# Residual stream kept as rows of tokens, with a row's sum from the residual addition and its sum of squares from ScalarE

### What is the reference?

```python
def _layer_norm(x, g, b):
    mu = jnp.mean(x, axis=-1, keepdims=True)
    xc = x - mu
    var = jnp.mean(xc * xc, axis=-1, keepdims=True)
    return xc * lax.rsqrt(var + LN_EPS) * g + b

for l in range(2):
    # layer 0: S5 state space || gMLP gating; layer 1: conformer convolution (31 taps, own layer norm)
    m = even_mixer(x) if l == 0 else odd_mixer(x)
    x = _layer_norm(ALPHA * x + m, ln_mix_g[l], ln_mix_b[l])
    gate = causal_dwconv(x @ w_gate[l], 3 taps) + b      # 1024 -> 2816
    h = (silu(gate) * (x @ w_up[l])) @ w_down[l]         # 2816 -> 1024
    x = _layer_norm(ALPHA * x + h, ln_ffn_g[l], ln_ffn_b[l])
```

### What does the change do?

`X32` becomes nine tiles `X32R` with 128 tokens on the partitions and 1024 channels along the free axis (the ninth holds the 16 sample tokens). In the output and down projections the activations are now the stationary operand and the weights the moving one, 512 channels wide. The residual addition leaves the sum of the row, ScalarE's Square the sum of squares; a few operations on one column follow, then two passes of VectorE over 1024 channels with gain and bias, which are loaded as rows into one buffer `GBT`. ScalarE casts the row to bf16, TensorE turns it by matmuls with the identity and ScalarE copies it to `XB`. Input and output rows go straight between memory and `X32R`. The token tiles of the first half become two of 512, those of the second 384, 384 and 272; the gate and up weights are used in groups of two units and then of one, where before they were three and then two; the odd mixer's own layer norm is finished for all tiles before its projection.

```diff
+    def act_row_sq(act, tag, i, n):
+        for h in range(2):
+            act.wait_ge(*S.res[tag, h])
+            act.activation(bank(("p", tag, h))[:n, :], X32R[i][:n, 512 * h:512 * h + 512], AF.Square, scale=1.0 / 32.0,
+                           accum_out=bn[:n, 2 + h:3 + h]).then_inc(*S.rsq(tag, h))
+    def dve_row_stats(dve, tag, i, n, src, wait_x):
+        for h in range(2):
+            dve.wait_ge(*S.proj[tag, h])
+            dve.scalar_tensor_tensor(x[:n, f], src(i)[:n, f], ALPHA, bank(("p", tag, h))[:n, :], ALU.mult, ALU.add,
+                                     accum_out=bn[:n, h:h + 1]).then_inc(*S.res(tag, h))
+    def dve_row_norm(dve, tag, i, n):
+        dve.reciprocal(bn[:n, 16:17], bn[:n, 15:16]).then_inc(*S.rrs(tag))
...
+        dve.scalar_tensor_tensor(x, x, bn[:n, 12:13], GBT[:n, 0, :], ALU.subtract, ALU.mult).then_inc(*S.rgain(tag))
+        dve.scalar_tensor_tensor(x, x, bn[:n, 16:17], GBT[:n, 1, :], ALU.mult, ALU.add).then_inc(*S.aff(tag))
+    def pe_project(pe, st, which, l, half, before=None):
+        for tag, i, c, n in tags:
+            for h in range(2):
+                bk = take_bank(pe, ("p", tag, h), "rsq", (tag, h))
+                half(bk[:n, :], h, i, c, n).then_inc(*S.proj(tag, h))
+            if (which, l) != ("ffn", 1) and i >= lag(which):        # lag is 2
+                pe_turn(pe, *[(t, c2, n2) for t, _, c2, n2 in tags][i - lag(which)])
+    def dve_project(dve, st, which, l, src, wait_x):
+        for tag, i, c, n in tags:
+            dve_row_stats(dve, tag, i, n, src, wait_x)
+            if i >= 1:
+                dve_row_norm(dve, t2, i2, n2)       # row i - 1
+            dve_row_var(dve, tag, i, n)             # four operations on one column
+    def act_project(act, st, which, l, before=None):
+        for tag, i, c, n in tags:
+            act_row_sq(act, tag, i, n)
+            act_root(act, tag, i, n)                # Sqrt on one column
+            if turned and i >= 1: act_cast(act, t2, i2, n2)     # row i - 1
+            if turned and i >= 2: act_turn(act, t2, c2, n2)     # row i - 2
-    UGROUPS = [[0, 1, 2], [3, 4], [5, 6], [7, 8], [9, 10]]
+    UGROUPS = [[0, 1], [2], [3], [4], [5], [6], [7], [8], [9], [10]]
-        return [(0, 344, 0), (344, 344, 1), (688, 336 + st * NS, 2)]
+        return [(0, 384, 0), (384, 384, 1), (768, 256 + NS, 2)] if st else [(0, 512, 0), (512, 512, 1)]
-            ins.then_inc(*S.dn_mm((st, "ffn", l, c0), m))
-        pe_project(pe, st, "ffn", l, block)
+                ins = pe.matmul(bk, HID[:, k, c:c + n], WDN[:, k, h * 512:(h + 1) * 512], start=k == 0,
+                                stop=k == NH - 1)
+    def sp_half_change(sp):
+        sp_load_x(sp, 1, 8)
+        sp.wait_ge(*S.up_mm[0, 1, NH - 1, LT0])
+        sp.dma_start(out=XB, in_=YMD).then_inc(*S.ym_in.dma(0))
+        for i in range(8):
+            sp_store_y(sp, 0, i)
+            if i == 7:
+                sp_gain(sp, (1, "mix", 0), (0, "ffn", 1))
+            if i:
+                sp.wait_ge(*S["ystored%d" % (i - 1)][0])
+                sp_load_x(sp, 1, i - 1)
-                pe_store_y(pe, 0, 0, 4)
-                pe_load_x(pe, 1, 0, 4)
-                pe_store_y(pe, 0, 4, 8)
-                pe_load_x(pe, 1, 4, 9)
-        pe_store_y(pe, 1, 0, 9)
```

More of the change, by code:

```diff
@@ L327, in build_program @@
     X32_W = G.w
-    X32 = G.take([128, 8, NCOL])
+    X32R = [G.take([128, 1024]) for _ in range(9)]
     XB_W = G.w
@@ L352, in build_program @@
     SGN = G.take([128, 8])
+    RBN = [G.take([128, 24]) for _ in range(2)]
     STG_W = G.w
+    GBT = G.take([128, 2, 1024])
     stg = [G.take([128, 1024]) for _ in range(2)]
[L355 to L358, removed]
+    XBT = G.take([128, 2, 512], BF16)
     STAGE = G.w
-    E_ = Region(STG_W + 7168)
+    E_ = Region(STG_W + 6144)
     COS8 = E_.take([128, 32, 128])
     SIN8 = E_.take([128, 32, 128])
+    BM_W = E_.w
     BM = E_.take([128, 32, 128], BF16)
@@ L388, in build_program @@
     SIGT = [W_.take([128, 512]) for _ in range(2)]
+    XST4 = W_.take([128, 1024], BF16)
+    AS = W_.take([NS, 512], BF16)
     assert W_.w <= XB_W
@@ L395, in build_program @@
     XST_W = V_.w
-    XST = [view(UT_W + 512 * i, [128, 1024], BF16) for i in range(4)] + [V_.take([128, 1024], BF16) for _ in range(2)]
-    assert V_.w <= STG_W + 7168
-    AS = view(XST_W, [NS, 512], BF16)
+    XST = [view(UT_W + 512 * i, [128, 1024], BF16) for i in range(4)] + [XST4]
+    assert V_.w <= STG_W + 6144
     M_ = Region(G32_W)
@@ L484, in build_program @@
     CFP = F_.take([128, NH, 2])
[L485 to L491, removed]
+    WDN = F_.take([128, NH, 1024], BF16)
+    XROWS = [view(STG_W + 6144 + 1024 * i, [128, 1024]) for i in range(8)]
+    assert STG_W + 6144 + 8192 <= BM_W
     O_ = Region(STAGE)
+    GB_W = O_.w
     GB = O_.take([128, 8, 30 + NCOL], BF16)
@@ L527, in e_tiles, with rows_of, row_covering @@
         return [(0, 512, 0), (512, 512, 1)] + ([(1024, NS, 2)] if st == 1 else [])
-    LAST = {st: tiles_of(st)[-1][0] for st in range(2)}
+    def rows_of(st):
+        return [(i, 128 * i, 128) for i in range(8)] + ([(8, 1024, NS)] if st else [])
+    ROW_LAST = {st: rows_of(st)[-1][0] for st in range(2)}
+    def row_covering(c0, n):
+        return (c0 + n - 1) // 128
     LT0 = tiles_of(0)[-1][2]
@@ L668, in plan_stats @@
     def plan_stats():
[L669 to L676, removed]
+        order = [(t[0], k) for st in range(2) for step in c_stats(st) for k, t in step]
         for i, item in enumerate(order):
@@ L762, in pe_project @@
[L762 to L809, removed]
-            for k in range(8):
-                dve_hat(dve, tag, n, k, X32[:, k, c0:c0 + n])
-                if k % 4 == 3:
-                    for j in range(k - 3, k + 1):
-                        dve_fin(dve, tag, n, j)
@@ L858, in wide_block @@
[L858 to L871 removed]
+        dve.tensor_tensor(x, x, ln_bufs(tag, n)[1], ALU.mult).then_inc(*S.hat(tag, k))
@@ new lines, in row_tags, with pe_turn @@
+    def row_tags(st, which, l):
+        return [((st, which, l, i), i, c, n) for (i, c, n) in rows_of(st)]
+    def pe_turn(pe, tag, c, n):
+        for h in range(2):
+            pe.wait_ge(*S.xbt[tag, h])
+            bk = take_bank(pe, ("xtr", tag, h), "xb", (tag, h))
+            for j in range(4):
+                ins = pe.matmul(bk[:, j * n:(j + 1) * n], XBT[:n, h, j * 128:(j + 1) * 128], identb[:n, :n],
+                                start=True, stop=True)
+            ins.then_inc(*S.xtr(tag, h))
@@ new lines, in act_root @@
+    def act_root(act, tag, i, n):
+        bn = RBN[i % 2]
+        act.wait_ge(*S.reps[tag])
+        act.activation(bn[:n, 15:16], bn[:n, 14:15], AF.Sqrt, scale=-1.0).then_inc(*S.rsd(tag))
+    def act_row_sq(act, tag, i, n):
+        bn = RBN[i % 2]
+        for h in range(2):
+            act.wait_ge(*S.res[tag, h])
+            act.activation(bank(("p", tag, h))[:n, :], X32R[i][:n, 512 * h:512 * h + 512], AF.Square, scale=1.0 / 32.0,
+                           accum_out=bn[:n, 2 + h:3 + h]).then_inc(*S.rsq(tag, h))
@@ new lines, in dve_row_stats @@
+    def dve_row_stats(dve, tag, i, n, src, wait_x):
+        bn = RBN[i % 2]
+        x = X32R[i]
+        if i >= 2:
+            dve.wait_ge(*S.aff[tag[:3] + (i - 2,)])
+        wait_x(i)
+        for h in range(2):
+            f = slice(512 * h, 512 * h + 512)
+            dve.wait_ge(*S.proj[tag, h])
+            dve.scalar_tensor_tensor(x[:n, f], src(i)[:n, f], ALPHA, bank(("p", tag, h))[:n, :], ALU.mult, ALU.add,
+                                     accum_out=bn[:n, h:h + 1]).then_inc(*S.res(tag, h))
@@ new lines, in lag @@
+    def lag(which):
+        return 2
+    def pe_project(pe, st, which, l, half, before=None):
+        tags = row_tags(st, which, l)
+        for tag, i, c, n in tags:
+            if before:
+                before(i)
+            for h in range(2):
+                bk = take_bank(pe, ("p", tag, h), "rsq", (tag, h))
+                half(bk[:n, :], h, i, c, n).then_inc(*S.proj(tag, h))
+            if (which, l) != ("ffn", 1) and i >= lag(which):
+                pe_turn(pe, *[(t, c2, n2) for t, _, c2, n2 in tags][i - lag(which)])
@@ new lines, in late_rows, with pe_late, act_late @@
+    def late_rows(st, which, l):
+        tags = row_tags(st, which, l)[-lag(which):]
+        return {2 * j + 1: t for j, t in enumerate(tags)}
+    def pe_late(pe, st, which, l, r):
+        if r in late_rows(st, which, l):
+            tag, i, c, n = late_rows(st, which, l)[r]
+            pe_turn(pe, tag, c, n)
+    def act_late(act, st, which, l, r):
+        late = late_rows(st, which, l)
+        if r in late:
+            tag, i, c, n = late[r]
+            act_turn(act, tag, c, n)
+            if r + 2 in late:
+                tag, i, c, n = late[r + 2]
+                act_cast(act, tag, i, n)
@@ new lines, in build_program, with plan_xbt, wide_half, half @@
+    XBT_BEFORE = {}
+    def plan_xbt():
+        was = None
+        for st in range(2):
```

(86 more changed lines are left out.)

402 lines of the change are left out of this document (150 added, 252 removed).

### What does the profiler show before the change?

One profiled execution on the slowest core, in us unless ns is written; L12 is line 12 of the kernel. 1 busy time (PEld: TensorE's weight loads), 2 busy tenths in 40 slices (PEclk: granted clock), 3 DMA queues, 4 the chain that ended last, 5 costly groups with the idle time before them and its releaser, 6 DMA issues.

```text
span 2024.7 us, 37186 instructions; the slowest of 8 cores (1965.1 to 2024.7 us)
## 1 busy us (share of the span) xinstructions
PE 1629.9 (80%) x11285; PEld 1046.8 (52%) x11285; DVE 1180.9 (58%) x2539; ACT 1006.7 (50%) x2511; POOL 66.6 (3%) x169
## 2 busy tenths in 40 slices
PE   3446765788999987668999977999888877996995
PEld 2324434555656654335666654666555433664664
DVE  7857176168653552587663548776264468764445
ACT  4332523476654432677663266665352377764433
POOL 2000000000010000000000000000000000000000
PEclk9777886699999999899999988999999887998998
DMA  8200212322566038222474142369606712347902
GB/s 152 31 12 1 32 30 45 99 50 44 94 109 118 1 65 187 48 42 44 77 141 86 48 169 45 64 127 106 77 1 151 162 54 44 62 70 73 85 5 85
DMA packets 55433, 148.51 MB, mean 73 GB/s; under 512 B 23611, under 2 KB 23739, under 8 KB 46825
## 3 DMA queue, kind: packets, MB, share of 16 engines
q0 software_dynamic: 16160, 93.89, 28.3%
q1 hardware_dynamic: 39081, 52.24, 11.3%
HBM read 223.47 MB, written 18.07 MB: 119 GB/s over the span
## 4 chain that ended last, share of the span: by engine, by line
PE 53%; DVE 19%; DMA 14%; issue 7%; ACT 4%; SPq 2%; DVEq 1%; ACTq 0%; POOLq 0%
PE bank L940 15%; PE bank L921 11%; PE bank L926 11%; DMA arena<-w_gu 8%; DVE arena L740 3%; DMA gsd<-arena 2%; PE bank L868 2%; DMA arena<-gsd 2%; DVE arena L742 2%; DVE arena L1967 2%; PE bank L1173 2%; PE bank L1149 1%; PE bank L1154 1%; DVE arena L793 1%; DVE arena L760 1%
## 5 line engine op out<-in xcount | busy, mean ns | idle before, releaser
L921 PE MATMUL bank<-arena 128*128 128x344 bf16 (+2 forms) x2112 | 358.0, 313 | 45.7 <-DMA arena<-w_gu 42.1
L926 PE MATMUL bank<-arena 128*128 128x344 bf16 (+2 forms) x2112 | 356.8, 312 | 11.3 <-DVE arena L1008 11.1
L940 PE MATMUL bank<-arena 128*128 128x344 bf16 (+2 forms) x2112 | 324.2, 310 | 10.1 <-issue 10.1
L921 PEld LDWEIGHTS bank<-arena 128*128 128x128 bf16 x2112 | 207.5, 99 | 155.4 <-issue 51.9
L926 PEld LDWEIGHTS bank<-arena 128*128 128x128 bf16 x2112 | 208.2, 99 | 117.9 <-issue 13.5
L940 PEld LDWEIGHTS bank<-arena 128*128 128x128 bf16 x2112 | 207.1, 98 | 112.4 <-issue 10.6
L1017 DVE SCALAR_TENSOR_TENSOR arena<-arena 128x344 f32<-128x344 f32 (+1 forms) x264 | 151.4, 573 | 181.4 <-ACT arena L984 181.2
L793 DVE SCALAR_TENSOR_TENSOR arena<-arena,bank 128x344 f32<-128x344 f32 (+2 forms) x192 | 97.3, 510 | 248.7 <-PE bank L940 204.5
L979 ACT COPY arena<-bank 128x344 f32<-128x344 f32 (+1 forms) x264 | 117.1, 444 | 234.8 <-PE bank L921 234.7
L708 ACT CAST arena<-arena 128x344 bf16<-128x344 f32 (+2 forms) x192 | 90.5, 472 | 238.0 <-DVE arena L793 226.5
L868 PE MATMUL bank<-arena 128*128 128x344 bf16 (+2 forms) x768 | 145.8, 334 | 36.4 <-ACT arena L1197 24.0
(11 more groups left out here) (242 smaller groups left out, 1908.4 us busy)
## 6 DMA issues: line engine op xcount, KB each, us to landing
arena<-w_gu POOLq DMA_DIRECT2D x44, 1024.0 KB, 10.0
arena<-w_dn POOLq DMA_DIRECT2D x32, 704.0 KB, 19.1
arena<-gsd SPq DMA_DIRECT2D x48, 263.0 KB, 11.2
arena<-xp SPq DMA_DIRECT2D x16, 512.0 KB, 12.1
arena<-w_inc POOLq DMA_DIRECT2D x8, 1024.0 KB, 21.9
yp<-arena SPq DMA_DIRECT2D x16, 512.0 KB, 3.4
gsd<-arena SPq DMA_DIRECT2D x16, 263.5 KB, 10.9
arena<-gsd SPq DMA_DIRECT2D x16, 262.8 KB, 12.4
```

The costliest lines, as they stand in the source:

```text
L921: ins = pe.matmul(gb[:, :n], sv[:, k, j * 128:(j + 1) * 128], XB[:, k, c0:c0 + n], start=k == 0, stop=k == 7)
L926: ins = pe.matmul(ub[:, :n], sv[:, k, 256 + j * 128:256 + (j + 1) * 128], XB[:, k, c0:c0 + n], start=k == 0, stop=k == 7)
L940: ins = pe.matmul(bk, WDN[:, m, k * 128:(k + 1) * 128], HID[:, k, c0:c0 + n], start=k == 0, stop=k == NH - 1)
```

### How long did it take before?

| what | value |
|---|---|
| median of three runs | 2025.19 us |
| profiled execution, span of the slowest core | 2024.7 us |
| TensorE matmuls busy | 1629.9 us (80%) |
| VectorE busy | 1180.9 us (58%) |
| ScalarE busy | 1006.7 us (50%) |
| chain that ended last | TensorE 53%, VectorE 19%, DMA 14%, issue 7%, ScalarE 4% |
| granted clock, mean of that core | 0.907 |
| last down-projection matmul ends | about 1991 us |

### What happened to the run time?

The edit saved 6.1% of the run time.

The changed kernel takes 1905.45 us (median; 2025.19 us before). The ratio is 0.9391, 95% interval 0.9338 to 0.9443: about 6% faster. The prediction was 1880 us, range 1830 to 1930. In its profiled execution the slowest core spans 1902.1 us.

The account below looks back on a forecast made before the run. TensorE was taken to bound gate, up and down stages, and to wait for VectorE and ScalarE around norms, change of halves and tail. Savings of 20, 30, 28, 38, 22 and 20 us, less 16, gave 142: 1883, rounded to 1880 us, range 1830 to 1930.

Parts of the forecast that it names:

- Waits for gate and up weights: Gate and up stages: using weights one unit at a time removes about 20 of 42 us of TensorE's waits for them.
- the premise that TensorE streams there almost without a gap: Gate, up and down stages: TensorE was taken to run nearly without idle time and to bound the time there.
- First projection stage: From the first projection matmul to steady feed-forward, 63 us before: eight rows of some 41 us replace it, 20 us off.
- convolution's norm and projection: First half, from the end of the convolution to full-speed feed-forward, 101 us before: 30 us off.
- their twin in the second half: Second half, the same norm and projection after the convolution: 28 us off.
- The row's price: Mixer projections: a row costs VectorE about 5 us in additions, two passes and small operations, against 3.5 us of TensorE.
- Change of halves: Between the halves, 87 us before: no transposes, one load of gain and bias, nine rows and a few us; 38 us off.
- Tail: From the last matmul to the end, 34 us before: shrinks to the last row's norm and store, 22 us off.
- Down stages: Removed sums pay for the turning, but the ninth row costs about 8 us in each of two stages: 16 us back.
- The strongest way to the other side: Mixer and down stages: handoffs and root table loads double a row to 10 us, ending near 2050 us; slower given 0.03.
- the three norm stages: First projection and the norm plus projection after each half's convolution: 20, 30 and 28 us off.

### Why the total came out near the forecast while its terms did not

The forecast was 1880 us and the measured time 1905.45 us, inside the range of 1830 to 1930 us. The main cause of the gain is idle time of TensorE that went in two places, and not a cheaper norm: it no longer waits for gate and up weights, and at the change of halves and at the end less work is left behind the last matmul, as rows are finished, stored and replaced one at a time. Of the 122.6 us between the slowest cores of the two profiled executions, 58.5 us are the gate and up stages; 40.6 us are the last down stage of the first half with the change of halves, 23.7 us the tail, 13.5 us the other down stages and 9.9 us the start; 19.6 us are lost in the odd mixer and 4.0 us in the four projection stages. On the mean of the eight cores, which gained 98 us, the change of halves with its down stage comes first with the same 40.6 us, and the gate and up stages gained 33 us.

- **Waits for gate and up weights, forecast 20 us.** The direction was right, the term mis-sized, and the premise that TensorE streams there almost without a gap did not hold. Using the weights in groups of two units and then one, alone in the old kernel, gave about 31 us (ratio 0.9848; medians 2029.49 and 1993.14 us), and no core waited for them any more. Putting the old groups back into the new kernel cost only 14 us (1919.66 us): its first half, with tiles of 512 tokens, waited 1.7 us and its second half 15.4 us. The 42 us that the forecast took its 20 from are the slowest core's; the other seven waited 9 to 19 us. One stall of 21.3 us on one core, in the profiled execution of before, makes the stages' 58.5 us look larger than the typical core's share: core 3 of the same execution spent 654 us in these four stages and the slowest core 689 us; after, it is 631 us. In the slowest core's last stage the mean granted clock was 0.93 of 2.4 GHz with the waits and 0.99 without them, but TensorE's busy time fell by 2.8 us only; the gain is the idle time.
- **First projection stage, forecast 20 us; convolution's norm and projection, forecast 30 us; their twin in the second half, forecast 28 us.** This is the step that failed. The row's price was right (5.2 us on VectorE for the forecast 5; its passes over 1024 channels took 1.27 and 1.28 us as forecast, though twice the 0.749 us row that was named as their source would be 1.5 us), and VectorE does set the pace: with one of its two 1024-channel passes left out, a row took 4.5 us and the kernel 31 us less by the medians. What failed was what the rows replace. The forecast took the whole way to full-speed gate and up as the old norm's cost (63 us, counted from 411 us; the first projection matmul is at 406.5 us, so 68 us). But gate and up had begun after 47 us, and in the rest TensorE worked on them: with the old norm and the new groups the whole gate and up stage took 160.4 us, for 155.5 us in the new kernel, so at most 5 us were lost there. Against 47 us, eight rows of 5.2 us and some 7 us of run-up are no gain: the stage went from 47.4 to 49.8 us, and the four of them from 242.2 to 246.2 us. After the first half's convolution the way to full-speed gate and up did fall by 24 us (101 to 77 us), but of that only 9 us came off the projection stage (66.8 to 57.8 us) and some 5 us off gate and up beyond what the grouping gives (160.5 us with the grouping alone, 155.3 us in the new kernel). In the second half the projection stage kept its 75 us.
- **The odd mixer, not in the forecast.** It lost 19.6 us. The norm of the convolution's output now keeps its buffers where the GLU output lies, and its first bf16 copy waits until that output is stored. TensorE's list is in order, so it stands still as well: it waited 21.9 us, in two places, the longer 14.0 us, for that copy, and the copy 27.2 us for the stores. The added wait was in the diff (for `gsd`, ahead of `dve_c_rb`) and was passed over. Another 6 us of the two stages stand between the last convolution matmul and the projection (8.2 and 8.1 us before, 10.8 and 11.5 us after), where this norm is now finished for all tiles first. Only the trace shows this, in the new kernel and in its variants; a version with other buffers was not tried.
- **Change of halves, forecast 38 us.** From the last down matmul to gate and up the way fell by 24 us (87.3 to 63.7 us). The gap of 34 us closed as forecast, but the first norm of the second half waits for 1 MB of gain and bias behind the stores (8.1 us), nine rows follow at 5.2 us, and a load of the convolution's cache of 7.2 us comes before gate and up; that load was there before and was left out of the estimate. The reason for the gain was also told too simply, as missing transposes. Leaving them out of the old kernel gave 14 us in all and next to nothing here (169.9 to 169.0 us for the down stage and the projection stage together). Holding stores and loads back until the last row, in the new kernel, cost 20 us by the medians (163.6 us for the same two stages; 139.8 us without). A row is finished, stored and replaced under the down projection of the next ones; a tile of channels is complete only with the last token. That overlap is 24 of the 30 us by which these two stages fell.
- **Tail, forecast 22 us: measured 23.7 us.** After the last matmul stand one wide row's norm and that of the row of 16 tokens, 10.0 us. Without transposes but with the old norm the tail took 28 us, so about three quarters of this gain (18 us) came with the row as the unit of the norm and of the store.
- **Down stages, forecast 16 us longer: the four took 20 us less, without the gap of 34 us.** The ninth row does cost a full pass of weights, 9.5 us. But the sums over partitions were 0.29 us after each of 24 blocks, about 7 us a stage, and the turning is 0.44 us after each of eight rows, in the two stages of the first layer only. The forecast set the two equal. In the first half the down stages so fell from 84.8 to 78.7 us and from 82.7 to 76.1 us on every core. In the second half the gain on the slowest core is a stall that the old kernel had there, 7.3 us without a cause that the profile shows: its stage took 97.5 us, the four cores without such a stall 88.5 us, and the rows 91.2 us, which is longer, as forecast, but by 3 us and not by 8. The new kernel isn't free of stalls in this stage in its variants either (99.6 us with bn_stats, for a ScalarE that waited for a store).
- **The strongest way to the other side** was that handoffs and a table load for each root would double a row to 10 us. This did not happen: a row took 5.2 us, and the profile has seven table loads at the root in the whole kernel, one for each stage but one.

The sums on ScalarE, from which the change has its name, are a small part. With bn_stats on VectorE and no Squares a row took 5.67 us for 5.23, and the four projection stages 7 us more; the profiled execution took 1920 us, of which 8 us stand in a down stage and come from another wait, and the timed ratio (0.9537, 0.9416 to 0.9657) can't be told from the new kernel's.

Put together, from the forecast of 142 us less: 71 us too much for the three norm stages (78 forecast, 6.5 found in their projection stages), 20 us lost in the odd mixer and 14 us at the change of halves are off; 38 us in the gate and up stages, 36 us in the down stages, 10 us at the start and 2 us in the tail are to be added, and 123 us remain. The total was near because the errors cancelled, not because the mechanism was read right. Of what is to be added, 21.3 us and 7.3 us are two stalls of the slowest core in the one profiled execution of the old kernel, which is luck.

### What carries over to other kernels?

Price what a stretch costs by what TensorE fails to do in it, not by its length until everything runs at full speed; a stage whose start overlaps the tail of another has only its gaps to give. A layout in which pieces finish one at a time is worth more than the transposes it saves, as stores, loads and the norm go under the matmuls of the next piece; ask of every buffer when its last piece is complete. With a ring of weight slots, a few buffers that are filled again in turn, count how much of the last tile is still to run when a slot comes free, and compare it with the load: using one unit at a time gave a quarter of this gain with one changed line.

### What did the runs show of the hardware?

- A VectorE pass over 1024 float32 elements with two tensor operands took 1.27 to 1.28 us, and over 512 elements, one of them in PSUM, 0.69 us. The Trainium skill, "VectorE: DVE Perf Modes", section "The TRN2 errata — SBUF-src ops pay a fixed extra latency per instruction", gives (N+151)/0.96 ns for a float32 tensor_tensor, 691 ns for 512 elements: the multiplication of 128x512 float32 tiles in the kernel after (a tensor_tensor with both operands in SBUF) has 692 ns in the mean of 16, which agrees.
- Operations on one column took 0.15 to 0.22 us each, and a chain of four dependent ones 1.28 us: as much as two bn_stats of 512 elements (1.28 us).
- With the stores and loads held back to the last row, the gain load of 1 MB took 9.74 us on the chain among them, for 8.13 us in the changed kernel. The Trainium skill, "Trainium Kernel Development and Optimization", section "Key Constraints", says that DMAs issued from the queues of SyncE, ScalarE and GpSimd run on the same 16 DMA engines and interleave. The stores, the row loads and the gain load stand in one queue here, and no run of this case changes the queue of a load.
- Of eight cores with the same program, the old kernel's ended in the order of their waits for gate and up weights (8.9 us of waits on the first, 42.1 us on the last); the spread of the cores was 60 us before, 27 us with the grouping alone and 17 us in the changed kernel.
